# Local attention on one core: other quotas of gate products, and a later place for the second maximum

### What is the reference?

```python
def window_gqa(q, k, v, q_c, k_c, v_c, sink, with_ctx):
    ...
        p_win, p_ctx = joint_softmax([jnp.where(valid, score(qg, k_win), -jnp.inf), score(qg, k_c)], sink_f)
        return values(p_win, v_win) + values(p_ctx, v_c)
...
def merge_branches(ys, gate_logits, w_branch, w_out):
    g = jax.nn.sigmoid(gate_logits.reshape(gate_logits.shape[:2] + (N_BRANCH, D_MODEL)))
    merged = sum(g[:, :, i] * (y @ w_branch[i]) for i, y in enumerate(ys))
    return merged @ w_out
```

### Which lines change?

The quotas of kind "a" are set anew for both layers: odd jobs, which have scores, mostly get 4 gate products (1 to 4), even jobs 6 to 14, and chunks now end in even jobs. The number of products ahead of a pair's values comes from a list, 6 in the first layer and 3 or 4 in the second, with 6 in the first entry. The tail is cut otherwise. On VectorE, the maximum of the second job of a pair moves from behind the first one to behind the copy of the turned probabilities, for kind "a" alone.

```diff
     QUOTA = {
-        "a": ([12] + FOUR + THREE + [6, 12, 6] + 2 * THREE + [12, 6, 6] + THREE + [6, 6, 12] + 2 * THREE + [6, 12, 6] +
-              2 * THREE + [9, 5, 5, 5] + [4, 4],
-              [12] + [5, 5, 5, 5, 4] + [5, 5, 5, 9] + [5, 5, 5, 5, 4] + [5, 5, 9, 5] + FOUR + [4, 4, 8, 4, 4] +
-              [5, 4, 4]),
+        "a": ([12] + 8 * [4, 8] + 5 * [4, 12, 2, 14, 4, 12],
+              [12] + 2 * [4, 6, 4, 6, 1, 10, 4, 6, 3, 8, 4, 6, 4, 6] + [4, 6]),
...
+    AHEAD_A = ([6] + 23 * [6], [6] + 2 * [4, 4, 3, 4, 4, 4, 4] + [4])
     HEAD = {"a": (12, 12), "c": (0, 0), "d": (20, 20)}
-    TAIL = {"a": ((3, 4, 9), (2, 3, 6)), "c": ((8, 8, 16), (8, 6, 18)), "d": ((8, 36, 12), (8, 17, 7))}
+    TAIL = {"a": ((4, 8, 12), (3, 4, 7)), "c": ((8, 8, 16), (8, 6, 18)), "d": ((8, 36, 12), (8, 17, 7))}
...
                 def before(i):
-                    return max(plan.quota[i] // 2, plan.quota[i] - 2) if kind == "a" else plan.quota[i] // 2
+                    return plan.AHEAD_A[l == DEPTH - 1][i // 2] if kind == "a" else plan.quota[i] // 2
...
-                        for j in range(i + 1, min(i + 3, len(jobs)) if i % 2 else 0):
+                        later = range(i + 1, min(i + 3, len(jobs)) if i % 2 else 0)
+                        for j in later if kind == "c" else later[:1]:
                             maxes(j)
                         denominators(i)
...
                     if kind != "d":
                         pt_copy(i)
+                    for j in later[1:] if kind == "a" else ():
+                        maxes(j)
```

### What did one profiled run look like?

How to read it: one execution, slowest core, us unless ns; L and a number is a source line. 1 busy time by engine, 2 the same in 40 slices (tenths; PEclk the granted TensorE clock), 3 DMA queues, 4 the chain that set the end, 5 groups by cost and what they waited for, 6 DMA issues and landing times. The chain is left out here.

```text
span 3191.0 us, 46191 instructions
## 1 busy us (share of the span) xinstructions
PE 3092.1 (97%) x18272; PEld 2788.7 (87%) x18272; DVE 1689.7 (53%) x3073; ACT 1158.7 (36%) x1963; POOL 223.7 (7%) x185
## 2 busy tenths in 40 slices
PE   8999999999999999999999999999999999899999
PEld 7999978998898889999999988877777887788887
DVE  4644466433366776763222575547544578664334
ACT  5233244333313544222212442435443236442223
POOL 0001100100020020000000010110100210100000
PEclk8999999999999999999999999999999999999999
DMA  9402411310242024531222453141321521443333
GB/s 297 127 30 68 136 40 28 126 60 27 80 165 63 31 80 150 165 108 51 75 66 59 148 166 95 57 142 39 108 67 40 185 73 41 146 145 98 106 88 103
DMA packets 353231, 309.32 MB, mean 97 GB/s; under 512 B 40638, under 2 KB 329356, under 8 KB 351756
## 3 DMA queue, kind: packets, MB, share of 16 engines
q1 hardware_dynamic: 331022, 240.65, 25.3%
q10 hardware_dynamic: 22014, 65.99, 5.6%
HBM read 272.89 MB, written 33.29 MB: 96 GB/s over the span
## 5 line engine op out<-in xcount | busy, mean ns | idle before, releaser
L1059 PE MATMUL ps<-u_hi,w_hi 128*128 128x384 f32 (+1 forms) x2040 | 589.0, 351 | 4.5 <-issue 3.0
L1059 PE MATMUL ps<-u_hi,w_lo 128*128 128x384 f32 (+1 forms) x2040 | 583.0, 348 | 0.0
L1059 PE MATMUL ps<-u_lo,w_hi 128*128 128x384 f32 (+1 forms) x2040 | 582.7, 348 | 0.0
L2291 DVE TENSOR_TENSOR w_lo<-w_raw,w_hi 128x2048 fp32r<-128x2048 f32 x129 | 297.6, 2307 | 349.7 <-ACT w_hi L1713 346.0
L1059 PEld LDWEIGHTS ps<-u_hi,w_hi 128*128 128x128 f32 x2040 | 369.8, 188 | 27.2 <-issue 7.3
L1059 PEld LDWEIGHTS ps<-u_hi,w_lo 128*128 128x128 f32 x2040 | 372.7, 188 | 18.6
L1059 PEld LDWEIGHTS ps<-u_lo,w_hi 128*128 128x128 f32 x2040 | 372.6, 188 | 17.9
L1418 PE MATMUL ps<-u_hi,w_hi 128*128 128x384 f32 (+1 forms) x816 | 305.5, 374 | 9.7 <-ACT space L2079 7.6
L1713 ACT ACTIVATE w_hi<-w_raw 128x2048 fp32r<-128x2048 f32 x129 | 246.0, 1907 | 147.4 <-issue 67.0
L1418 PE MATMUL ps<-u_hi,w_lo 128*128 128x384 f32 (+1 forms) x816 | 296.4, 363 | 0.2
L1418 PE MATMUL ps<-u_lo,w_hi 128*128 128x384 f32 (+1 forms) x816 | 295.3, 362 | 0.0
(11 more groups left out here) (320 smaller groups left out, 5256.9 us busy)
## 6 DMA issues: line engine op xcount, KB each, us to landing
w_raw<-in_w_in SPq DMA_DIRECT2D x288, 256.0 KB, 3.8
w_raw<-in_w_gate_up SPq DMA_DIRECT2D x176, 256.0 KB, 3.9
space<-in_w_mod SPq DMA_DIRECT2D x40, 1024.0 KB, 5.3
w_raw<-in_w_down SPq DMA_DIRECT2D x114, 192.0 KB, 2.9
w_raw<-in_w_branch SPq DMA_DIRECT2D x64, 256.0 KB, 3.7
w_raw<-in_w_out SPq DMA_DIRECT2D x48, 256.0 KB, 3.7
m_scratch<-space ACTq DMA_DIRECT2D x3, 3072.0 KB, 10.7
space<-m_scratch ACTq DMA_DIRECT2D x3, 3072.0 KB, 10.2
```

Source lines behind the costliest of these rows:

```text
L1059: last = nc.tensor.matmul(ps[:, 2 * (t % 2) + b, 0:a1 - a0], wv[w][:, k, j * P:(j + 1) * P], xx[:, k, a0:a1], start=(k == 0 and w == 0 and ...
L2291: V.tensor_tensor(w_lo[slot][:, :], w_raw[slot][:, :], w_hi[slot][:, :].bitcast(F32), ALU.subtract).then_inc(w_lo_done, 1)
```

### What were the times without the change?

| | |
|---|---|
| median of 3 runs | 3194.18 us (3191.39 to 3194.52) |
| profiled execution, its own time | 3193.18 us |
| its span | 3191.0 us |
| PE busy | 3092.1 us (97%) |
| DVE busy | 1689.7 us (53%) |
| ACT busy | 1158.7 us (36%) |
| one weight load of a gate product (L1418) | 188 ns |

### What happened to the run time?

About level: a run takes 0.29% more time than it did.

The changed kernel takes 3203.43 us (3198.68 to 3207.35, 11 runs) against 3194.52 us (3191.39 to 3199.57, 11 runs): ratio 1.0029, 95% interval 1.0022 to 1.0037. It is slower by about 9 us, outside the forecast range.

A forecast was written before the change was run, and what follows sets the result against it. TensorE, busy 97% of the span, sets the time, so only its idle moments can be won: 5 us from evictions plus 2 from reciprocals, less 2 against, net 5 us less, 3189 us, between 3183 and 3195.

The forecast's parts named there:

- reciprocal and copy come about a microsecond earlier: At a pair's values: moving VectorE's second maximum (0.82 and 0.81 us for both maxima) behind the copy brings both earlier.
- 5 us back from the eviction of the gate bank: Gate products' waits for ScalarE to empty the one gate bank, 6.3 us over both layers: about 5 us won.
- The term for the reciprocals: Waits for the reciprocal opening a pair's values, 4.2 us: 2 us won, as ScalarE's half of the copy hardly moves.
- The allowance of 2 us against: Loss from second-layer pairs with fewer products, near 0.7 us twice, and context tiles losing 24 products during weight splits.
- The way to slower that was named: Late second exponential frees score banks late: next scores wait 0.4 us in most of 39 pairs, 3200 us; slower 0.12.

### Why was the prediction wrong?

The prediction was 3189 us, some 5 us faster; the time was 3203.43 us, 8.9 us slower. The main cause is the new quotas. In the eight odd jobs that follow a finished tile of eight heads they leave 2 to 4 gate products behind the scores where the old lists had 8 to 12, and there VectorE's copy of the turned probabilities is late: ahead of it VectorE computes `y_lo`, the low part of the finished tile, which waits for ScalarE's `y_hi`. TensorE's waits for that copy rose from 1.9 to 9.8 us. With `y_lo` moved behind the copy and nothing else changed, those waits were gone and the time fell by 11.2 us, to 3192.25 us.

The two halves of the change were also timed apart, against 3194.65 us. The new order under the old quotas took 3191.27 us (ratio 0.9987, 0.9978 to 0.9996). The new quotas under the old order took 3202.1 us (1.0026, 1.0016 to 1.0037). So the quotas lose with either order. With the old one the form is another: 10.9 us of waits for reciprocals in 26 pairs and 5.8 us for the copy in the eight jobs. The new quotas moved the weight splits and the tail too, but with `y_lo` behind the copy the loss is gone with both as they are.

- **The step that failed first: that with the second maximum behind the copy "reciprocal and copy come about a microsecond earlier".** In an ordinary pair they do: the copy starts 2.74 us after the first gate product behind the scores before, and 1.76 us after. In the eight jobs after a tile it comes as late as before with either order (3.45 us in one of them), since `y_lo` and not the maximum sets it. The prediction read an ordinary pair and took it for all, and it had no term for taking the uneven 12s and 9s of the old list away. They were the cover for exactly these jobs.
- **The step that failed second: 5 us back from the eviction of the gate bank, as ScalarE in a job without scores has no exponential ahead of it.** It has: the exponential of the pair's second job is queued at the end of the odd job, ahead of the even job's eviction, and it waits for the second maximum, which is now late. The eviction's waits rose from 6.3 to 8.3 us. With `y_lo` behind the copy alone they were 6.1 us, so the rise went with the late copy, but the 5 us did not come. With the eviction placed ahead of the second exponential as well, they were 0.6 us and the kernel took 3185.99 us, 6.3 us less than with `y_lo` behind the copy alone. Of ScalarE and VectorE the Trainium skill, "Perfetto Trace Analysis", section "Tensor Engine Instruction (MATMUL, LD_WEIGHTS)", says that their execution queues are strictly first in, first out. The trace agrees: in one pair the chunk's last product was made ahead of values that began at 492.76, yet its eviction began at 494.69, right behind the exponential's last instruction (494.60).
- **The term for the reciprocals held.** The forecast was 2 of 4.2 us back, as ScalarE's half of the copy would then hold the values. The waits for the reciprocals fell by 3.8 us, and 2.1 us of waits for ScalarE's copy came where there had been none, 1.7 us net. But 1.3 us of the 2.1 was in the first layer, which the prediction took as covered.
- **The allowance of 2 us against covered the wrong places.** It was meant for two thin pairs of the second layer, 0.7 us each, and for weight splits. In the thin pairs TensorE waited 0.49 and 0.67 us for reciprocals and ScalarE's copy, near what was allowed, and it never waited for a weight split in these stages. The jobs after a tile were not in the sum at all.
- **The way to slower that was named did not happen.** It was that the late second exponential would hold the next scores, at 0.4 us in most pairs. Waits of the scores for an exponential were 0.2 us in each layer, once, as before. Slower came by the copy and the eviction.

Together: the copy +7.9 us, the eviction +2.0, ScalarE's copy +2.1, the reciprocals -3.8, net +8.2 of the 9.47 us by which the two attention stages grew. The rest is TensorE's busy time, 1.6 us less in the first stage and 2.9 us more in the second, where TensorE ran at half clock for a while. Against the kernel with `y_lo` behind the copy, whose clock there is 1.00 and whose products are the same, that stage has 4.33 us more busy time. That the waits brought the half clock is likely, but not shown (last section).

### What carries over to other kernels?

An odd number in a tuned schedule is a question for the trace: before it is smoothed away, look at what the other engines do in just that job. When work is moved so that a wait may end sooner, follow the releasing engine's own queue to the instruction ahead of the release: here the bank's eviction stood behind an exponential of another job. And a pair in the middle of a tile does not stand for the pair after its end. The plan itself was not lost: with `y_lo` behind the copy and the eviction ahead of the second exponential, the new quotas took 3185.99 us, 8.7 us less than the kernel before.

### What did the runs show of the hardware?

TensorE's granted clock fell to half for two short stretches of the second layer, each right behind waits. Here are the stretches of the kernel after; the columns are the stretch in us and its length, then the busy us of PE, PEld, DVE, ACT and POOL with instruction counts, the granted clock, the DMA's busy share, GB/s:

```profile
2180.00:2183.00 3.00, 1.53 (x19) 1.09 (x18) 2.46 (x8) 2.25 (x7) 0.00 (x0) 1.00 0.97 301
2183.00:2186.00 3.00, 3.00 (x8) 2.26 (x9) 0.00 (x0) 0.00 (x0) 0.00 (x0) 0.53 0.09 33
2198.00:2201.00 3.00, 1.31 (x20) 1.07 (x20) 2.83 (x9) 1.54 (x4) 0.00 (x0) 0.88 0.01 3
2201.00:2204.00 3.00, 2.93 (x9) 2.25 (x9) 0.22 (x1) 0.01 (x1) 0.00 (x0) 0.50 0.00 0
```

Twice TensorE was busy for only about half of 3 us (1.53 and 1.31), and then the granted clock fell to 0.53 and 0.50, the 1.2 GHz level. The longest single wait was 1.40 us: ahead of the first fall lay waits of 0.20, 0.29 and 0.98 us, ahead of the second 1.40 us for the copy and 1.25 us for the eviction. So the clock can fall without a long wait, and a short one can then cost more than its length.

But waits of that size do not always bring it. The kernel with `y_lo` behind the copy has the first group of waits again, 0.20, 0.28 and 0.98 us, and its clock stayed at 1.00 there and in the whole stage. And in the first layer of the kernel after, waits of 1.62 us for the copy and 1.24 us for the eviction left it at 1.00:

```profile
2172.67:2175.67 3.00, 1.53 (x19) 1.09 (x18) 2.47 (x8) 2.25 (x7) 0.00 (x0) 1.00 0.98 299
2175.67:2178.67 3.00, 3.00 (x19) 2.41 (x21) 0.42 (x1) 0.73 (x2) 0.00 (x0) 1.00 0.10 36
...
492.30:495.30 3.00, 1.31 (x20) 1.09 (x21) 2.40 (x8) 1.45 (x4) 0.00 (x0) 1.00 0.00 0
495.30:498.30 3.00, 2.98 (x21) 2.73 (x23) 0.42 (x1) 0.78 (x2) 0.00 (x0) 1.00 0.02 5
```

The first two lines are of the kernel with `y_lo` behind the copy, the last two of the kernel after. What decides between these cases stays open.

The stretches are from one profiled execution. Of the others only the mean clock of the whole execution is on record. The three of the changed kernel at 0.992 took 3205.35 to 3207.35 us, the three at 0.995 took 3198.68 to 3202.86 us. At 0.995 the kernel before took 3192.2 to 3197.77 us (14 executions), so the clock is not the whole loss.
